# A hybrid decoder layer on eight cores: VectorE's, ScalarE's and TensorE's hand-written orders changed around the convolution

**Profile.** One profiled execution on the slowest core, in us unless ns is written; L12 is line 12 of the kernel. 1 busy time (PEld: TensorE's weight loads), 2 busy tenths in 40 slices (PEclk: granted clock), 3 DMA queues, 4 the chain that ended last, 5 costly groups with the idle time before them and its releaser, 6 DMA issues.

```text
span 322.6 us, 4880 instructions; the slowest of 8 cores (318.7 to 322.6 us)
## 1 busy us (share of the span) xinstructions
PE 305.3 (95%) x1993; PEld 271.0 (84%) x1993; DVE 193.8 (60%) x248; ACT 169.6 (53%) x260; POOL 18.2 (6%) x67
## 2 busy tenths in 40 slices
PE   5699999999768999899999999999999999999996
PEld 5488888899545787899898999999999989898984
DVE  1385794895956746856928273655656454546443
ACT  3276787899479962668343443525243343534310
POOL 1001131003012210000000000000000000000000
PEclk9999999999979999999999999999999999999999
DMA  6999994451330332127774544554646473740003
GB/s 133 283 303 344 326 299 149 147 193 53 130 132 2 130 132 96 48 119 262 253 249 150 199 183 166 188 187 157 227 136 256 133 260 130 221 171 2 0 2 130
DMA packets 8950, 53.89 MB, mean 167 GB/s; under 512 B 1120, under 2 KB 1248, under 8 KB 3040
## 3 DMA queue, kind: packets, MB, share of 16 engines
q1 hardware_dynamic: 8928, 53.58, 48.9%
HBM read 52.52 MB, written 1.05 MB: 166 GB/s over the span
## 4 chain that ended last, share of the span: by engine, by line
PE 80%; DVE 8%; ACT 4%; DMA 3%; issue 1%; SPq 1%; POOL 1%; DVEq 0%; ACTq 0%
PE bank L154 25%; PE bank L155 25%; PE bank L156 25%; DMA x_then_y<-in_x 3%; DVE weights_low L1099 2%; PE bank L387 2%; DVE probs L1189 2%; DVE row_max L1194 1%; ACT weights_high L784 1%; ACT probs L908 1%; PE bank L571 1%; PE bank L544 1%; PE bank L558 1%; ACT probs L897 1%; DVE conv_sum L1232 1%
## 5 line engine op out<-in xcount | busy, mean ns | idle before, releaser
L1099 DVE TENSOR_TENSOR weights_low<-weights_raw,weights_high 128x2048 fp32r<-128x2048 f32 x44 | 100.8, 2291 | 45.2 <-ACT weights_high L784 45.2
L784 ACT ACTIVATE weights_high<-weights_raw 128x2048 fp32r<-128x2048 f32 x44 | 83.9, 1914 | 77.2 <-PE bank L156 77.2
L154 PE MATMUL bank<-y_high,weights_high 128*128 128x256 f32 x352 | 99.2, 282 | 0.9 <-DVE y_low L1277 0.9
L156 PE MATMUL bank<-y_high,weights_low 128*128 128x256 f32 x352 | 98.9, 281 | 0.0
L155 PE MATMUL bank<-y_low,weights_high 128*128 128x256 f32 x352 | 98.9, 281 | 0.0
L154 PEld LDWEIGHTS bank<-y_high,weights_high 128*128 128x128 f32 x352 | 66.3, 188 | 1.5 <-issue 1.1
L155 PEld LDWEIGHTS bank<-y_low,weights_high 128*128 128x128 f32 x352 | 66.3, 188 | 0.4
L156 PEld LDWEIGHTS bank<-y_high,weights_low 128*128 128x128 f32 x352 | 66.3, 188 | 0.0
L155 PE MATMUL bank<-weights_low,hid_high 128*128 128x512 f32 x88 | 34.8, 395 | 0.0
L156 PE MATMUL bank<-weights_high,hid_low 128*128 128x512 f32 x88 | 34.8, 395 | 0.0
L154 PE MATMUL bank<-weights_high,hid_high 128*128 128x512 f32 x88 | 34.8, 395 | 0.0
(11 more groups left out here) (203 smaller groups left out, 411.3 us busy)
## 6 DMA issues: line engine op xcount, KB each, us to landing
weights_raw<-in_pieces SPq DMA_DIRECT2D x45, 1024.0 KB, 4.9
mask<-in_masks SPq DMA_DIRECT2D x1, 1536.0 KB, 18.3
weights_raw<-in_pieces SPq DMA_DIRECT2D x4, 256.0 KB, 6.8
mem_rows<-in_mem SPq DMA_DIRECT2D x2, 512.0 KB, 17.7
out<-x_then_y SPq DMA_DIRECT2D x4, 256.0 KB, 2.0
x_then_y<-in_x SPq DMA_DIRECT2D x2, 256.0 KB, 4.6
x_then_y<-in_x SPq DMA_DIRECT2D x1, 512.0 KB, 11.1
halo_rows<-in_x SPq DMA_DIRECT2D x1, 512.0 KB, 14.3
```

What stands on the lines that cost most here:

```text
L154: pe.matmul(out, sh, mh, start=start, stop=False)
L156: return pe.matmul(out, sl, mh, start=False, stop=stop)
L784: act.activation(weights(m.wh, i), m.raw[:, i % RAW_SLOTS, :], ACT.Copy).then_inc(s.high_ready, 1)
L1099: dve.tensor_tensor(weights(m.wl, i), m.raw[:, i % RAW_SLOTS, :], weights(m.wh, i), ALU.subtract).then_inc(s.low_ready, 1)
```

**Starting point.**

| what | value |
|---|---|
| runs before | median 322.0 us (321.63 to 323.06, 3 runs) |
| the profiled execution | 324.51 us |
| its span on the slowest core (6) | 322.6 us |
| spans of the eight cores | 318.7 to 322.6 us |
| TensorE matmuls busy | 305.3 us, 95% |
| VectorE busy | 193.8 us, 60% |
| ScalarE busy | 169.6 us, 53% |
| GpSimd busy | 18.2 us, 6% |
| DMA | 53.89 MB, mean 167 GB/s |
| chain that ended last | PE 80%, DVE 8%, ACT 4%, DMA 3% |

**Change tried.** It only moves calls within the three lists; no call is added, removed or altered.

- TensorE: `out_conv(0, 1)` ahead of `mean_squares("attn0")`; `out_conv(1, 1)` and `window_values(1)` ahead of `turn_probs(8)` and `turn_probs(9)`.
- ScalarE: `take_turned("kmT")` ahead of scaling 4 and 5; `roots("conv")` ahead of exps 8 and 9; takes 6 and 7 ahead of scaling 8 and 9 and of `high(11)`; `high_y` of y0a and y1a ahead of `high(14)`.
- VectorE: `gate(1)` and `convolve()` ahead of inverting 4 and 5; `low(9)` behind maxima 6 and 7; `conv_output()` ahead of inverting 6 and 7, `maxima(8)` ahead of `low_conv()`; `low(10)` behind `group_means("conv")`; the adds of conv01 and conv11 ahead of maxima 10 and 11, and these ahead of `low(11)`; `group_means("mem1")` ahead of `low(13)`.

```
--- before.py
+++ after.py
@@ -727,12 +727,12 @@
                 turn_probs(6)
                 turn_probs(7)
                 scores(10, 11)
+                out_conv(0, 1)
                 mean_squares("attn0", (0,), MEAN_A, (0,))
-                out_conv(0, 1)
+                out_conv(1, 1)
+                window_values(1)
                 turn_probs(8)
                 turn_probs(9)
-                window_values(1)
-                out_conv(1, 1)
                 out_attn(0, 0)
                 memory_values(0)
                 mean_squares("attn1", (0,), MEAN_A, (1,))
@@ -1023,9 +1023,9 @@
                 exps(5)
                 take_pT(2)
                 take_pT(3)
+                take_turned("kmT", m.kmT[:, :, :], m.cols[:, MKG:MKG + 1])
                 scale_probs(4)
                 scale_probs(5)
-                take_turned("kmT", m.kmT[:, :, :], m.cols[:, MKG:MKG + 1])
                 high(10)
                 exps(6)
                 exps(7)
@@ -1034,15 +1034,15 @@
                 scale_probs(7)
                 take_pT(4)
                 take_pT(5)
+                roots("conv")
                 exps(8)
                 exps(9)
-                roots("conv")
                 split_mix("pv0", range(0, 4), 0)
+                take_pT(6)
+                take_pT(7)
                 scale_probs(8)
                 scale_probs(9)
                 high(11)
-                take_pT(6)
-                take_pT(7)
                 take_pT(8)
                 take_pT(9)
                 roots("attn0")
@@ -1060,9 +1060,9 @@
                 high(13)
                 split_mix("mpv1", range(6, 8), 1)
                 roots("mem1")
-                high(14)
                 high_y("y0a")
                 high_y("y1a")
+                high(14)
                 high_y("y0b")
                 high_y("y1b")
 
@@ -1359,32 +1359,32 @@
                 gate(0)
                 maxima(4)
                 maxima(5)
+                gate(1)
+                convolve()
                 invert(4)
                 invert(5)
-                low(9)
-                gate(1)
-                convolve()
                 maxima(6)
                 maxima(7)
-                low(10)
+                low(9)
+                conv_output()
                 invert(6)
                 invert(7)
-                conv_output()
+                maxima(8)
                 low_conv()
-                maxima(8)
                 maxima(9)
                 group_means("conv")
+                low(10)
                 invert(8)
                 invert(9)
                 add("conv", 0, 0, None)
                 add("conv", 1, 0, None)
                 low_mix("pv0", range(0, 4), 0, "attn0")
                 group_means("attn0")
-                low(11)
+                add("conv", 0, 1, None)
+                add("conv", 1, 1, None)
                 maxima(10)
                 maxima(11)
-                add("conv", 0, 1, None)
-                add("conv", 1, 1, None)
+                low(11)
                 low_mix("pv1", range(0, 4), 1, "attn1")
                 invert(10)
                 invert(11)
@@ -1398,8 +1398,8 @@
                 low_mix("mpv1", range(6, 8), 1, "mem1")
                 add("mem", 0, 0, "attn")
                 add("mem", 0, 1, "attn")
+                group_means("mem1")
                 low(13)
-                group_means("mem1")
                 add("mem", 1, 0, "attn")
                 add("attn", 1, 1, "conv")
                 low_y("y0a")
```

2 lines of the change are left out of this document (removed).

**Predicted.** TensorE's own work was taken as the limit almost everywhere. The reorderings bring the first gate matmul from 131.78 to 126.30 us, 5.5 us off the median of 322.0: 316.5 us, range 315.0 to 319.2.

**After the run.** Change in run time: -1.2%.

The changed kernel takes 318.44 us (median of 4 runs, 317.37 to 319.67); the kernel before, beside it, 322.53. The ratio is **0.9876, 95% interval 0.9856 to 0.9897**: 4.0 us faster (3.3 to 4.6), where 5.5 were forecast (a ratio of 0.983). The profiled execution took 317.37 us, with spans of 313.5 to 315.4 us.

A forecast was written before the change was run, and what follows sets the result against it.

The forecast's parts named there:

- VectorE's convolution first: VectorE runs gate(1) and convolution while waiting for exps 4 and 5; out_conv(0, 0) starts at 88.45 instead of 92.69.
- ScalarE's queue: ScalarE's work from split_conv() to exps(9), with roots("conv") in front; TensorE waits, scores(10, 11) starting at 93.4, not 92.7.
- The price beside VectorE's subtraction: GpSimd's Newton steps of conv are held until low(10), slowed, ends; out_conv(0, 1) starts 0.45 us late.
- The new wait: TensorE idles 2.1 us ahead of memory_values(0) for low_mix("pv1"), which still starts 4.06 us earlier, at 106.03.
- the y part: Rounding y ahead of piece 14 starts 0.65 after the turning; the first gate matmul comes at 126.30 against 131.78.
- nothing else comes late: Behind memory_values(0) nothing else is late, so turning y(0, 0) moves from 127.02 to 122.96.
- Behind the gate: TensorE is busy all 180.00 us from 136 to 316 us, so time won before the first gate matmul is kept.
- Rival (b): The gain is given back waiting at piece 15's first matmul, in the worst case all: 322.0 us; chance 0.05.
- rival (d): Slower: the clock falls ahead of memory_values(0) and stays low, 324.0 us; chance 0.03.
- Rival (a): TensorE's clock falls in the new 2.1 us wait, costing 1.7 to 3.4 us: 318.2 to 319.9; chance 0.19.

The follow-up runs named there:

- e10: The changed kernel with invert(4) and invert(5) again ahead of gate(1) and convolve(); first conv_c row to first gate matmul 58.6 us on four undisturbed cores.
- e6: The changed kernel with ScalarE's whole list as before; first conv_c row to first gate matmul at shortest 59.3 us, against the changed kernel's 56.5.
- e11: The changed kernel with low(10) behind add(conv, 0, 1); first conv_c row to first gate matmul 56.3 to 56.5 us on four cores, 57.7 on four.
- e4: The changed kernel with high(14) again ahead of rounding y0a and y1a; ratio to the kernel before 0.9901 (0.9880 to 0.9922).
- e2: The kernel before with 12 extra, unread matmuls ahead of out_conv(0, 0), inside its idle 2.90 us; ratio to the kernel before 0.9989 (0.9973 to 1.0005).
- e1: The changed kernel with 8 extra, unread matmuls ahead of memory_values(0), inside TensorE's idle 2.15 us; 317.31 us, ratio to the kernel before 0.9813.
- e3: The changed kernel with split_mix(pv1) ahead of takes 8 and 9, low_mix(pv1) ahead of maxima 10, and scaling/inverting 10 and 11 earlier; ratio to before 0.9947.
- e7: The changed kernel with VectorE's whole list as before; first conv_c row to first gate matmul at shortest 63.6 us, against the changed kernel's 56.5.
- e12: The kernel before with VectorE's new list alone; first conv_c row to first gate matmul 61.1 us on one core, 62.4 to 63.9 on seven.

**Why the prediction was right or wrong.**

- **VectorE's convolution first: right.** 18.85 us forecast for out_conv(0, 0), 18.70 measured; the part won from idle time, 2.0, measured as 2.1 to 2.2 (e10).
- **ScalarE's queue: right.** The wait ahead of scores(10, 11) is 0.62 for 0.7, released by the exps. The move of kmT, which the prediction names without a price, carries more than it says: without it out_conv(0, 0) is 1.2 us later (e6).
- **The price beside VectorE's subtraction: mis-sized, 0.45 us forecast, 0 measured.** The steps were held as forecast: one of 0.19 us takes 1.70 beside `low(10)` and another 2.25 beside `low(11)`. The Trainium skill (GPSIMD Engine Reference, § 1 Specifications) states contention when VectorE has two SBUF inputs; these rows agree with it. But the subtraction was not slowed (2.28) and ended 0.4 us sooner than in the sum, the add of conv00 was ready just before scores(10, 11) had ended, and without the clash nothing moves (e11).
- **The new wait and the y part: right; "nothing else comes late": missed by 0.3 us.** Turning 8 comes 0.55 us sooner than forecast, 0.45 of it the clash that did not count. Behind memory_values(0) 0.3 us are lost at the sums of mem0. The two go opposite ways, so that 56.49 comes so near to 56.70 is in part luck. From turning 8 to memory_values(0) it is 6.03 us, forecast and measured (103.76 - 97.73). The y part is 1.4 us (e4).
- **Behind the gate: right.** Rival (b) and rival (d) did not occur.
- **Rival (a): the step that failed.** I gave it 0.19, because it "must strike the slowest core". It struck 3 of 8 cores in the profiled execution and 18 of 40 at that wait, so some of eight cores are nearly always struck. The slowest core was a struck one in the profiled executions of e4, e6 and e11, though not in the changed kernel's own. It was therefore the likely case and belonged in the sum. Its price was too high, 1.7 to 3.4 us against 1.0 to 1.4 measured at most cores. From the median of 322.53 us that the kernel before had beside it, less 5.7 for the distance and with 1.2 for a strike, it is 318.0; measured are 318.44, and the 0.4 us between lie within the interval of the ratio. The forecast of 316.5 was made for a kernel in which no clock falls. That the fallen clock had been free before and would count now was right (e2, e1).

So the parts give 5.7 us and 4.0 are left. The clock takes back most of the 1.7 between them: 1.2 at a struck core, 1 to 3 by e1. Whether the rest is scatter of the two medians is not shown. Not settled either is which of the cores are struck in an execution; the traces show only that it varies from run to run.

**What to carry to other kernels.**

A hand-written order is a set of lists that must fit: VectorE's new list alone was worth 1.1 us on one core here and nothing on the slowest ones, the other two lists alone nothing on any, and a wait removed at its root came back as a larger one (3.63 us for 2.15) because a one-column read stood behind a long subtraction; put such small bank-freeing reads ahead of the long work. When an edit takes the slack out of a path, look again at what that slack was hiding, TensorE's fallen clock above all, and on several cores count the chance that any one is struck, not a given one. A distance compares orders only between cores whose granted clock stayed whole: in e3 and e7 it had fallen on all eight, and 1.5 and 1.6 us looked like the order's. A wait that cannot be removed can be filled with products that nobody reads, if the bank is free: that was worth 1 to 3 us.

**What I had not expected of the hardware.**

- The clock falls on some cores and not on others after the same wait of 2.12 to 2.16 us (18 of 40). After longer waits more cores fell: 13 of 16 after 3.04 us, all eight after 3.63. After waits of 1.69 us (e6, e12) it fell on none of 16.
- GpSimd's small operation is held whole while VectorE's 128x2048 subtraction runs: 0.19 us becomes 1.70 or 2.25. In the earlier trace rows the subtraction paid too (2.46 us, beside a product of 128x128); beside the small steps it did not (2.28 and 2.29).
